# Attention's steps for prompt and stream: where projection, norms, maxima, stream chunks and divisions stand in the order

## The chip, the cores and the metric

The kernel runs on one core of a Trainium2 chip. The metric is the time of one execution on the device in microseconds. Comparisons rest on medians of several executions; the profile is one more execution, recorded by the hardware profiler.

## The reference, cut to what matters

One layer of a streaming encoder, for a prompt of 1024 positions and for 64 new positions of a running stream with 2048 past ones. Between the first projection and the mixture of experts stands this attention, with 16 heads of 64:

```
q = _rmsnorm(q.reshape(B, T, N_HEADS, HEAD_DIM), q_norm_g)
k = _rmsnorm(k.reshape(B, T, N_HEADS, HEAD_DIM), k_norm_g)
lf = log_sigmoid(f_logit + b_f)
c_all = cumsum(concatenate([lf_hist, lf]))
s = einsum('bqhd,bkhd->bhqk', q_blk, k) * scale
s = s + cq_blk - ckT
s = where(k_pos <= q_pos, s, NEG_INF)
p = softmax(s)
out = einsum('bhqk,bkhd->bqhd', p, v)
```

The keys and values after the norm are outputs too. The rest of the layer (recurrence, output projections, router, experts) isn't touched by the change.

## The kernel before

The function attend goes over eight pairs of heads: a loop of passes, and a last pass on its own. A pass i computes attention of pair i and at the same time projects pair i+1. All engines have a program of their own in order; semaphores tie them. The order of work is written out by hand in tables that all engines read alike.

A pass has NS = 24 steps, one for each block of 128 keys by up to 512 queries of the prompt. Four units (STEPS, UNITS) stand for the two heads by the two halves of the queries: steps 0 to 3 (head 0, queries 0 to 511), 4 to 11 (head 0, 512 to 1023), 12 to 15 and 16 to 23 (head 1). In step s TensorE computes the scores of step s+1 into st_ps (score, L1108 to L1113), and weighs the values with the exponents of step s into out_ps (weigh, L1128); ScalarE takes the exponent between them (L1331). After a unit's last step VectorE divides: a reciprocal of the sums, and a product (take_out, L1503 and L1504). out_ps has two buffers, used by units in turn.

Into each step, before weigh (part 0) and after it (part 1), these are put:

- project quarters: a quarter is two of eight k-slices of one tile of 128 positions, for q, k and v of the next pair: six matmuls (L101 to L103) into the one accumulator proj_ps. 36 quarters make nine tiles. After a tile ScalarE copies v and q, k away (take_tile, L1269 and L1270) and squares, VectorE sums the squares (L1429). QUARTERS says how many stand in each part of a step, for steps 0 to 11: three a step.
- the norm of the next pair: mean and reciprocal on VectorE (L1434, L1435), square root on ScalarE (L1286, then a small exponent that brings back the exponent's table), and products on VectorE in three parts of three tiles (L1444, L1445), after steps 12 to 15.
- qk0 and qk1: turns (transposes) of normed q and k of head 0 of the next pair, and head 1 of this one, two tiles each, into turn_ps; ScalarE copies them (L1291, L1292), VectorE makes the rest (L1456).
- max n: scores of one chunk into the one bank max_ps (L1052, L1055), reduced by VectorE (L1467). 24 for a pair; the first nine of the next pair stand at the end of a pass. rows u: the maxima of a unit are turned to rows (L1043), and ScalarE copies them; a unit's scores need them.
- the stream, in five chunks n: past (turn keys of the past, L1176), ss (scores, L1196 to L1202, here in proj_ps; maximum by VectorE L1527, exponent by ScalarE L1364), sp (turn of probabilities, L1209), sw (weighing, L1222), and at last the sum over chunks (L1542 to L1548, in the item sw of the last chunk) and o (turn of the result, L1233). qs turns the stream's q and k.
- on ScalarE, rounding of the next but one pair's weights (round_w, L1281; the other part by GpSimd, rest_w, L960). Three loads of weights per pair go through two buffers w_raw, issued by SyncE.

Turns share the two banks of turn_ps: each use takes the bank of its number's parity, and TensorE waits until the use two before is taken.

## Time and profile before

| | |
|---|---|
| time, median of 3 runs | 2785.89 us (2785.89, 2787.43, 2763.63) |
| profiled execution | 2765.4 us, span 2764.0 us |
| busy TensorE, weight load | 82%, 64% |
| busy VectorE, ScalarE, GpSimd | 47%, 40%, 8% |
| TensorE's granted clock, mean | 0.899 |

The span goes from the first to the last instruction. The clock is that which TensorE was granted, as a share of 2.4 GHz. Shares of busy time are means over stages that differ: the preparation, attention, two output projections with the recurrence between them, and the experts from about 1600 us on.

### The profile page before, as it was taken

Reading aid. Unit: us, or ns where it says so; the run is one execution under the profiler, and the core shown is the slowest. Engines: PE = TensorE matmul, PEld = TensorE weight load, DVE = VectorE, ACT = ScalarE, POOL = GpSimd, SP = SyncE. Lnnn points to the kernel's source line nnn. Section 1 sums busy time; section 2 is a strip of 40 time slices with the busy share of each in tenths; the row PEclk is TensorE's granted clock in tenths of the full one; section 3 lists DMA queues with packets and bytes.
Section 4 is the critical chain, followed back from the end, with each engine's and each line's share of the span. In section 5 each row is a group of like instructions: output and inputs, shape, how many; then the busy total and the mean of one; then the engine's idle time right before and its main releaser. Section 6 shows DMA issues by size and latency. Waiting matters only on the chain. (4 is left out here: it accounts for less than half of the span.)

```text
span 2764.0 us, 36120 instructions
## 1 busy us (share of the span) xinstructions
PE 2278.5 (82%) x11080; PEld 1767.2 (64%) x11080; DVE 1311.3 (47%) x1516; ACT 1107.2 (40%) x1491; POOL 216.3 (8%) x278
## 2 busy tenths in 40 slices
PE   4469788787979697789989968998944999999991
PEld 2456566565747474489978858994523777766660
DVE  4333444444343534421145553121143888888884
ACT  3223333333233333331146642111113777777770
POOL 0210111101010201000011110000002000000002
PEclk9779898898989797889999988999966999999995
DMA  2210201010111201041146543116006999999996
GB/s 84 64 40 9 71 24 55 24 55 24 55 39 40 58 6 56 2 124 38 30 136 188 174 135 111 46 30 226 1 15 246 368 385 388 388 381 380 385 344 235
DMA packets 207114, 377.28 MB, mean 136 GB/s; under 512 B 20508, under 2 KB 128200, under 8 KB 206968
## 3 DMA queue, kind: packets, MB, share of 16 engines
q1 hardware_dynamic: 184680, 302.07, 31.7%
q0 software_dynamic: 18784, 61.92, 7.1%
q10 hardware_dynamic: 3584, 12.58, 1.1%
q8 instruction: 20, 0.33, 0.0%
q14 instruction: 46, 0.38, 0.0%
HBM read 301.87 MB, written 74.66 MB: 136 GB/s over the span
## 5 line engine op out<-in xcount | busy, mean ns | idle before, releaser
L2110 DVE TENSOR_TENSOR e_w_lo<-e_raw,e_w_hi 128x2048 fp32r<-128x2048 f32 x192 | 437.9, 2290 | 96.5 <-ACT e_w_hi L2037 83.9
L2037 ACT CAST e_w_hi<-e_raw 128x2048 fp32r<-128x2048 f32 x192 | 367.6, 1917 | 95.4 <-DMA e_raw<-w_down_e 44.1
L101 PE MATMUL proj_ps<-w_qkv_hi,xh 128*128 128x384 f32 x544 | 212.5, 391 | 22.0 <-PEq L286 19.2
L1128 PE MATMUL out_ps<-mT 128*128 128x512 f32 (+3 forms) x384 | 191.6, 585 | 0.0
L103 PE MATMUL proj_ps<-w_qkv_hi,xl 128*128 128x384 f32 x544 | 185.8, 342 | 0.0
L102 PE MATMUL proj_ps<-w_qkv_lo,xh 128*128 128x384 f32 x544 | 185.6, 341 | 0.0
L1331 ACT ACTIVATE mT<-st_ps 128x512 f32<-128x512 f32 x192 | 93.5, 490 | 162.4 <-PE st_ps L1113 112.8
L1052 PE MATMUL max_ps<-qk_high 66*128 66x512 f32 (+1 forms) x192 | 87.4, 455 | 85.6 <-DVE neg_part L1467 63.3
L1467 DVE TENSOR_REDUCE neg_part<-max_ps 128x1 f32<-128x512 f32 (+3 forms) x128 | 75.5, 590 | 130.8 <-PE max_ps L1052 92.2
L101 PEld LDWEIGHTS proj_ps<-w_qkv_hi,xh 128*128 128x128 f32 x544 | 106.2, 195 | 48.2 <-issue 46.2
L1649 PE MATMUL m_prod<-m_w_o,mT 128*128 128x512 f32 (+1 forms) x288 | 127.6, 602 | 11.0 <-DMA m_w_o<-w_o 11.0
L1429 DVE TENSOR_REDUCE qk_rstd<-qk_squares 128x4 f32<-128x256 f32 x72 | 30.3, 420 | 208.5 <-ACT qk_squares L1276 208.5
L101 PE MATMUL e_gate_ps<-e_w_hi,e_xT_hi 128*96 128x512 f32 x256 | 105.6, 413 | 17.4 <-DVE e_w_lo L2110 10.4
L102 PEld LDWEIGHTS proj_ps<-w_qkv_lo,xh 128*128 128x128 f32 x544 | 105.6, 194 | 9.8 <-issue 7.5
L1052 PEld LDWEIGHTS max_ps<-qk_high 66*128 66x128 f32 x192 | 42.3, 220 | 108.5 <-issue 98.0
L101 PE MATMUL e_y_ps<-e_w_hi,e_hT_hi 128*96 128x512 f32 x256 | 103.3, 404 | 9.5 <-DVE e_hT_lo L2118 9.5
L1503 DVE RECIPROCAL out_T<-out_ps 64x512 f32<-64x512 f32 x32 | 107.4, 3355 | 7.0 <-DVE qk_cross L1456 2.4
L103 PEld LDWEIGHTS proj_ps<-w_qkv_hi,xl 128*128 128x128 f32 x544 | 104.6, 192 | 0.0
L1649 PEld LDWEIGHTS m_prod<-m_w_o,mT 128*128 128x128 f32 (+1 forms) x288 | 53.3, 188 | 79.7 <-issue 68.4
L103 PE MATMUL e_gate_ps<-e_w_hi,e_xT_lo 128*96 128x512 f32 x256 | 102.6, 401 | 0.0
L102 PE MATMUL e_gate_ps<-e_w_lo,e_xT_hi 128*96 128x512 f32 x256 | 102.3, 400 | 0.0
L1456 DVE TENSOR_TENSOR qk_cross<-turn_ps,qk_high 64x256 fp32r<-64x256 f32 x128 | 53.4, 417 | 100.9 <-ACT qk_cross L1292 98.6
(402 smaller groups left out, 5373.1 us busy)
## 6 DMA issues: line engine op xcount, KB each, us to landing
e_raw<-w_gate_e SPq DMA_DIRECT2D x64, 1024.0 KB, 13.5
e_raw<-w_up_e SPq DMA_DIRECT2D x64, 1024.0 KB, 13.6
e_raw<-w_down_e SPq DMA_DIRECT2D x64, 1024.0 KB, 12.0
slot_x<-zrows POOLq DMA_DIRECT2D x48, 440.0 KB, 6.4
e_x<-slot_x SPq DMA_DIRECT2D x33, 384.0 KB, 10.7
w_raw<-w_in SPq DMA_DIRECT2D x24, 512.0 KB, 4.7
slot_y<-e_y ACTq DMA_DIRECT2D x32, 384.0 KB, 6.1
slot_y<-zrows POOLq DMA_DIRECT2D x24, 352.0 KB, 9.6
```

The lines of the kernel that those rows point to most:

```text
L101: nc.tensor.matmul(out, a_hi, b_hi, start=start, stop=False)
L102: nc.tensor.matmul(out, a_hi, b_lo, start=False, stop=False)
L103: return nc.tensor.matmul(out, a_lo, b_hi, start=False, stop=stop)
L1052: last = te.matmul(max_ps[:, 0:w], high[0:HD + 2, h, 0, t * P:(t + 1) * P], high[0:HD + 2, h, 1, c0:c0 + w], start=True, stop=not diagonal)
L1128: te.matmul(out_ps[u % 2][:, q0 - c * BANK:BANK], v_one[:, j, h, :], probsT[s % 2][:, 0:q1 - q0], start=(j == 0), stop=(s == last_step(u)) ...
L1331: sc.activation(probsT[s % 2][:, 0:q1 - q0], st_ps[s % 2][:, 0:q1 - q0], ACT.Exp).then_inc(exp_ready, 1)
L1456: v.tensor_tensor(halves(cross[into, h, z, cols]), by_z[:, z, :, :], halves(high[0:HD, h, z, cols]), ALU.subtract).then_inc(cross_ready[h], 1)
L1467: v.tensor_reduce(out, max_ps[:, 0:w], X_AXIS, ALU.max, negate=True).then_inc(max_taken, 1)
L1503: chain(v.reciprocal(into, out_ps[u % 2][other, :]))
L1649: last = te.matmul(prod[0:rows(t), t % 2, c * BANK:(c + 1) * BANK], g.mT[:, k, t * P:t * P + rows(t)], w_o[:, k, c * BANK:(c + 1) * BANK], ...
L2037: sc.copy(w_hi[u][:, :], w.raw[c][:, :]).then_inc(wh_ready, 1)
L2110: v.tensor_tensor(w_lo[u][:, :], w.raw[c][:, :], w_hi[u][:, :], ALU.subtract).then_inc(wl_ready, 1)
```

## The change

- The 36 quarters stand in steps 3 to 16 instead of 0 to 11 (PROJECT).
- The norm of the next pair is made in two halves (HALVES: tiles 0 to 3 and 4 to 8), each with its mean, its square root and its return to the exponent's table, and its products in four parts (NORMS: 2, 2, 2 and 3 tiles). kv_ready counts parts, and the turns qk0 wait for their own part alone. The norms stand at steps 8 to 10 and 16 to 18.
- The items of SLOTS stand elsewhere: the stream's chunks go from step 4 to 20 instead of 11 to 22, their scores go into turn_ps as a further use of its banks instead of proj_ps, and ScalarE frees the bank after the exponent. Maxima keep another distance from the turns. Ten maxima of the next pair stand ahead instead of nine. The stream's sum is an item of its own.
- The division of a unit is made in four pieces of 128 queries, each placed as an item; the last unit's four stand together at the end of the pass.
- Rounding of weights goes from steps 13, 13, 15 to 18, 19, 21, and GpSimd's order of copies and rests follows.

```diff
-    QUARTERS = {0: (1, 2), 1: (1, 2), 2: (2, 1), 3: (1, 2)}
-    PROJECT_SLOTS = 12
-    W_AT = {13: (0, 1), 15: (2,)}
-    ROOT_AT, NORM_AT = 12, {13: 0, 14: 1, 15: 2}
-    NORM_PARTS = 3
+    PROJECT = {3: (1, 2), 4: (1, 2), 5: (1, 2), 6: (1, 1), 7: (1, 2), 8: (1, 1),
+               9: (1, 2), 10: (1, 1), 11: (1, 2), 12: (1, 2), 13: (1, 1), 14: (1, 2), 15: (1, 2), 16: (0, 1)}
+    HALVES, NORMS = ((0, 4), (4, NT)), ((0, 2), (2, 4), (4, 6), (6, NT))
...
-             13: ((("max", 23),), (("sp", 0), ("past", 1))), 14: ((("rows", 3),), (("ss", 1), ("sw", 0))),
...
+             16: ((("max", 1), ("sp", 3), ("out", 8)), (("mean", 1), ("out", 9))),
+             17: ((("max", 2), ("root", 1), ("out", 10)), (("sw", 3), ("ss", 4), ("out", 11))),
+             18: ((("max", 3), ("norm", 2)), (("sp", 4), ("norm", 3), ("w", 0))), 19: ((("qk0", 2),), (("rows", 0), ("w", 1))),
...
@@ GpSimd, a pass @@
                     load_c(i + 1, 0)
-                    if more:
-                        for n in range(3):
-                            rest_w(i + 2, n)
-                    pool.wait_ge(kv_ready, i + 2)
+                    copy_high(i + 1, 0, 0)
+                    pool.wait_ge(kv_ready, i * BATCHES + 2 * BATCHES)
...
                     take_v(i + 1, 0)
-                    for c in range(2):
-                        copy_high(i + 1, 0, c)
+                    if more:
+                        rest_w(i + 2, 0)
+                        rest_w(i + 2, 1)
...
                     load_c_stream(i + 1)
+                    copy_high(i + 1, 0, 1)
+                    if more:
+                        rest_w(i + 2, 2)
@@ TensorE @@
-                            if item == ("qk0", 0):
-                                pe.wait_ge(kv_ready, i + 2)
+                            if what == "qk0":
+                                pe.wait_ge(kv_ready, (i + 1) * BATCHES + n + 1)
...
+                            bank = bank_of(item)
...
-                                te.matmul(proj_ps[:, :], q_s[:, :], kT_past[:, cols], start=True, stop=False)
-                                te.matmul(proj_ps[:, :], which[:, :], c_past[:, cols], start=False, stop=True).then_inc(ss_ready, 1)
+                                te.matmul(turn_ps[:, bank, :], q_s[:, :], kT_past[:, cols], start=True, stop=False)
+                                te.matmul(turn_ps[:, bank, :], which[:, :], c_past[:, cols], start=False, stop=True).then_inc(turned, 1)
@@ ScalarE @@
+                            act.wait_ge(soft_ready, i * NP + n + 1)
+                            alone(act, g)
+                            act.sem_inc(turn_taken[bank], 1)
+                        elif what == "root":
+                            root(i + 1, n)
+                            sc.activation(warm[:, :], g.ident[:, 0:1], ACT.Exp).then_inc(chain_a, 1)
@@ VectorE @@
+                def norm(chain, p, n):
+
+                    t0, t1 = NORMS[n]
+                    dve.wait_ge(rstd_ready, p * 2 + n // 2 + 1)
+                    alone(dve, g)
+                    span = qk_sb[:, t0:t1, :, :]
+                    chain(v.tensor_tensor(span, span, rstd[:, t0:t1, :].unsqueeze(3).to_broadcast([P, t1 - t0, 4, HD]), ALU.mult))
+                    chain(v.tensor_tensor(span, span, gain[:, :, :].unsqueeze(1).to_broadcast([P, t1 - t0, 4, HD]), ALU.mult), kv_ready)
...
-                        into = out_T[mine, c * BANK:(c + 1) * BANK]
-                        chain(v.reciprocal(into, out_ps[u % 2][other, :]))
-                        chain(v.tensor_tensor(into, out_ps[u % 2][mine, :], into, ALU.mult), out_taken)
+                        n0, n1 = q * BANK // OUTS, (q + 1) * BANK // OUTS
+                        into = out_T[mine, c * BANK + n0:c * BANK + n1]
+                        chain(v.reciprocal(into, out_ps[u % 2][other, n0:n1]))
+                        chain(v.tensor_tensor(into, out_ps[u % 2][mine, n0:n1], into, ALU.mult), out_taken if q == OUTS - 1 else None)
```

VectorE at the mean of the next pair (in before, step 11; its square sums and reciprocal, then a maximum and the division of unit 1):

```order
L1434 TENSOR_SCALAR qk_rstd<-qk_rstd 128x36
L82 REGISTER_ALU
L1435 RECIPROCAL qk_rstd<-qk_rstd 128x36
L82 REGISTER_ALU
L1463 REGISTER_ALU
L1467 TENSOR_REDUCE neg_part<-max_ps 128x1
L1503 RECIPROCAL out_T<-out_ps 64x512
L82 REGISTER_ALU
L1504 TENSOR_TENSOR out_T<-out_ps,out_T 64x512
```

VectorE at the second mean in the changed kernel (steps 16 and 17, pieces of unit 2):

```order
L1440 TENSOR_SCALAR qk_rstd<-qk_rstd 128x20
L82 REGISTER_ALU
L1441 RECIPROCAL qk_rstd<-qk_rstd 128x20
L82 REGISTER_ALU
L1511 RECIPROCAL out_T<-out_ps 64x128
L82 REGISTER_ALU
L1512 TENSOR_TENSOR out_T<-out_ps,out_T 64x128
L82 REGISTER_ALU
L1467 REGISTER_ALU
L1471 TENSOR_REDUCE extra<-max_ps 128x1
L1511 RECIPROCAL out_T<-out_ps 64x128
```

The mean is over five tiles instead of nine, and pieces of a division stand behind it and on both sides of a maximum.

TensorE at the start of a pass, after the scores of step 0, in the kernel before (a maximum behind the first quarter):

```order
L1110 MATMUL st_ps<-qk_cross 128x384
L1113 MATMUL st_ps<-ident_bf,causal 128x128
L1244 ISA
L101 MATMUL proj_ps<-w_qkv_hi,xh 128x384
L102 MATMUL proj_ps<-w_qkv_lo,xh 128x384
L103 MATMUL proj_ps<-w_qkv_hi,xl 128x384
```

and the same place in the changed kernel, up to maximum 10 and the scores of step 2:

```order
L1115 MATMUL st_ps<-qk_cross 128x384
L1118 MATMUL st_ps<-ident_bf,causal 128x128
L1125 ISA
L1131 REGISTER_ALU
L1133 MATMUL out_ps<-mT 128x512
L1093 ISA
L1042 MATMUL turn_ps<-ident,qk_sb 64x128 x4
L1151 REGISTER_ALU
L1057 MATMUL max_ps<-qk_high 128x512
L1113 MATMUL st_ps<-qk_high 128x256
```

No quarter and no maximum stands ahead of the first weighing, and the turn of qk1 stands ahead of maximum 10.

VectorE at the end of a pass of the kernel before (copies of o, then the last division):

```order
L1553 COPY out_T<-turn_ps 64x64
L82 REGISTER_ALU
L1553 COPY out_T<-turn_ps 64x64
L82 REGISTER_ALU
L1503 RECIPROCAL out_T<-out_ps 64x512
L82 REGISTER_ALU
L1504 TENSOR_TENSOR out_T<-out_ps,out_T 64x512
L82 REGISTER_ALU
L1577 REGISTER_ALU
```

and of the changed kernel:

```order
L1565 COPY out_T<-turn_ps 64x64
L82 REGISTER_ALU
L1467 REGISTER_ALU
L1471 TENSOR_REDUCE neg_part<-max_ps 128x1
L1511 RECIPROCAL out_T<-out_ps 64x128
L82 REGISTER_ALU
L1512 TENSOR_TENSOR out_T<-out_ps,out_T 64x128
L82 REGISTER_ALU
L1511 RECIPROCAL out_T<-out_ps 64x128
```

Maximum 9 of the next pair is now taken ahead of the division, and the division goes on with three more pairs of a piece.

## Rows read from the trace of the kernel before

**Rows 1.** busy time by stretch: us, PE, PEld, DVE, ACT, POOL (instructions), clock, DMA, GB/s

```profile
464.50:509.10 44.60, 43.71 (x240) 37.33 (x238) 12.62 (x21) 13.47 (x36) 1.12 (x2) 1.00 0.00 0
509.10:538.50 29.40, 19.99 (x84) 11.89 (x83) 18.15 (x22) 14.68 (x27) 8.09 (x4) 0.83 0.20 55
538.50:574.20 35.70, 23.94 (x107) 14.85 (x105) 15.79 (x38) 10.28 (x24) 5.81 (x10) 0.80 0.19 51
445.40:574.20 128.80, 106.68 (x518) 79.70 (x518) 55.71 (x95) 45.76 (x102) 15.63 (x17) 0.88 0.15 42
1092.00:1106.10 14.10, 11.24 (x44) 6.34 (x44) 8.82 (x13) 4.22 (x9) 1.34 (x3) 0.73 0.29 92
1106.10:1174.00 67.90, 49.92 (x221) 30.23 (x220) 32.44 (x52) 21.76 (x49) 0.61 (x1) 0.88 0.00 1
```

**Rows 2.** TensorE's waits, 190 to 1174 us: us in total, times, longest

```profile
PE max_ps L1052 <- DVE neg_part L1467: 61.3, 45, 3.9
PE turn_ps L1209 <- ACT mT L1364: 28.5, 15, 3.8
PE turn_ps L1037 <- DVEq L84: 18.9, 7, 3.5
PE max_ps L1052 <- DVE extra L1467: 17.4, 8, 2.7
PE turn_ps L1176 <- DVEq L1522: 10.5, 7, 1.7
...
PE turn_ps L1037 <- DVEq L1522: 4.1, 8, 0.6
```

**Rows 3.** TensorE in order of time: start us, us, engine, line, operation

```profile
447.41 0.67 PE L101 MATMUL proj_ps<-w_qkv_hi,xh 128*128 128x384 f32 x1
...
449.48 0.52 PE L1052 MATMUL max_ps<-qk_high 66*128 66x384 f32 x1
...
474.58 0.33 PE L101 MATMUL proj_ps<-w_qkv_hi,xh 128*128 128x384 f32 x1
...
475.62 0.28 PE L1052 MATMUL max_ps<-qk_high 66*128 66x256 f32 x1
...
1154.56 1.10 PE L1196 MATMUL proj_ps<-mT,q_s 128*128 128x512 f32 x2
...
1156.00 1.16 PE L1222 MATMUL turn_ps<-mT 128*128 128x128 f32 x8
1156.92 0.48 PE L1108 MATMUL st_ps<-qk_high 67*128 67x512 f32 x1
```

**Rows 4.** VectorE's groups by line and shape: busy us, mean ns, idle before

```profile
L1503 DVE RECIPROCAL out_T<-out_ps 64x512 f32<-64x512 f32 x32 | 107.4, 3355 | 7.0 <-DVE qk_cross L1456 2.4 <-DVE out_T L1553 2.1 <-PE out_ps L1128 1.3
L1467 DVE TENSOR_REDUCE neg_part<-max_ps 128x1 f32<-128x512 f32 x77 | 53.1, 690 | 96.9 <-PE max_ps L1052 89.2 <-PE max_ps L1055 4.8 <-DVE out_T L1504 2.6
...
L1504 DVE TENSOR_TENSOR out_T<-out_ps,out_T 64x512 f32<-64x512 f32 x32 | 22.0, 689 | 1.1
...
L1435 DVE RECIPROCAL qk_rstd<-qk_rstd 128x36 f32<-128x36 f32 x7 | 2.6, 378 | 0.2
```

**Rows 5.** the norm's first product on qk_sb: ns min/median/max, first and last start

```profile
L1444 DVE TENSOR_TENSOR qk_sb<-qk_sb,qk_rstd x24: 957/959/2979, 156.4 to 1049.0; 128x768 f32<-128x768 f32 x24
```

**Rows 6.** VectorE in the prologue and ScalarE at the root, in order of time

```profile
156.41 0.96 DVE L1444 TENSOR_TENSOR qk_sb<-qk_sb,qk_rstd 128x768 f32<-128x768 f32 x1 [1.84 <-ACT qk_rstd L1286]
...
519.07 1.28 ACT L1286 ACT_TABLE_LOAD   x1
```

**Rows 7.** TensorE at the end of a pass, in order of time

```profile
561.78 0.47 PE L1052 MATMUL max_ps<-qk_high 66*128 66x512 f32 x1 [2.10 <-DVE extra L1467]
...
574.31 0.76 PE L1108 MATMUL st_ps<-qk_high 67*128 67x512 f32 x1 [0.48 <-issue]
```

**Rows 8.** DMA issues of a pass: KB each, median us to landing

```profile
w_raw<-w_in SPq DMA_DIRECT2D x3, 512.0 KB, 5.3
...
mT<-cache_k SPq DMA_DIRECT2D x1, 1024.0 KB, 5.8
```

More of the change, by code:

```diff
@@ L806, in attend @@
-    FIRST_MAXES = 9
-    later = lambda item: item[0] == "qk0" or item == ("rows", 0) or (item[0] == "max" and item[1] < FIRST_MAXES)
+             4: ((("out", 0),), (("past", 0), ("out", 1))), 5: ((("max", 12), ("out", 2)), (("ss", 0), ("out", 3))),
+             6: ((("max", 13), ("sp", 0)), (("past", 1),)), 7: ((("max", 14), ("sw", 0)), (("ss", 1),)),
+             8: ((("max", 15), ("sp", 1)), (("past", 2), ("mean", 0))), 9: ((("rows", 2), ("root", 0)), (("max", 16), ("ss", 2))),
+             10: ((("max", 17), ("norm", 0)), (("sw", 1), ("norm", 1))), 11: ((("max", 18), ("sp", 2)), (("qk0", 0),)),
@@ L808, in attend @@
+             20: ((("qk0", 3),), (("sw", 4),)), 21: ((("max", 4),), (("max", 5), ("w", 2))),
+             22: ((("max", 6),), (("max", 7), ("sum", 0))), 23: ((("max", 8), ("o", 0)), (("max", 9),))}
+    FIRST_MAXES = 10
+    NO_TURN = ("max", "out", "mean", "root", "norm", "w", "sum")
+    later = lambda item: item[0] in ("qk0", "mean", "root", "norm", "w") or item == ("rows", 0) or (item[0] == "max" and item[1] < FIRST_MAXES)
     items = lambda s, part, ahead: [e for e in SLOTS[s][part] if ahead or not later(e)]
@@ L811, in turns_of @@
     def turns_of(ahead):
-        order = [e for s in range(NS) for part in range(2) for e in items(s, part, ahead) if e[0] not in ("max", "ss")]
+        order = [e for s in range(NS) for part in range(2) for e in items(s, part, ahead) if e[0] not in NO_TURN]
         return {use: m for m, use in enumerate(order)}
@@ L1305, in _ @@
                     take_tile(0, t, (proj_ps, out_ps[1])[t % 2], first=True)
-                root(0)
+                for half in range(2):
+                    root(0, half)
                 for n in range(2):
@@ L1398, in step @@
                                 fill(item)
-                        if ahead and s == ROOT_AT:
-                            root(i + 1)
-                            sc.activation(warm[:, :], g.ident[:, 0:1], ACT.Exp).then_inc(chain_a, 1)
-                        if more and s in W_AT:
-                            for n in W_AT[s]:
-                                round_w(i + 2, n)
                 with act.Fori(0, PAIRS - 2) as i:
@@ L1557, in step @@
                     for s in range(NS):
[L1558 removed]
+                        counts = PROJECT[s] if ahead and s in PROJECT else (0, 0)
                         for part in range(2):
@@ L1565, in step @@
                                 fill(item)
-                            if part == 0 and s and STEPS[s - 1][0] != STEPS[s][0]:
-                                take_out(STEPS[s - 1][0])
-                        if ahead and s == PROJECT_SLOTS - 1:
-                            mean(chain, i + 1)
-                        if ahead and s in NORM_AT:
-                            norm_part(chain, i + 1, NORM_AT[s])
-                    take_out(3)
+                    for q in range(OUTS):
+                        take_out(3 * OUTS + q)
                     dve.sem_inc(pair_done, 1)
```

127 lines of the change are left out of this document (61 added, 66 removed), and 3 rows, old and new, of the table SLOTS.

## The prediction

> **What bounds the kernel now.** I read the busy times by stretch first. Attention's loop fills the span from about 190 to 1174 us: seven passes over head pairs that also project the next pair, and an eighth that doesn't. A pass takes 128.8 us [rows 1], and it falls in two unlike halves. In its clean part TensorE is busy 43.7 of 44.6 us at a granted clock of 1.00: a step (scores, three project quarters, maximum, weighing) is bound by TensorE there. In the 65.1 us of the last twelve steps TensorE is busy 20.0 of 29.4 and 23.9 of 35.7 us at clocks 0.83 and 0.80: nothing fills it, all the stream's work, the norms and the second head's roots stand here one after another. The waits of TensorE say on what [rows 2]: over the 984 us it waited 61.3 + 17.4 us for a maximum to be taken off max_ps, 28.5 us for the stream's softmax before its turn, 18.9 us for the norm, 10.5 + 4.1 us for a turn bank. These sum to 141 us, some 18 a pass. What a pass takes beyond that and its dense work is work at half clock.
>
> The change takes the nine quarters of steps 0 to 2 to steps 12 to 16 and starts the stream at step 4 instead of 11. Quarters then stand over most of the stream's waits; what is gained depends on what the stretches without projection (steps 17 to 23 and 0 to 2) then cost.
>
> **Steps 3 to 16, with projection.** The clean 44.6 us [rows 1] are nine steps (3 to 11) with 27 quarters, nine maxima, one rows item and one past item. The new fourteen steps have 36 quarters. A quarter is 1.04 us from its first matmul (474.58) to the row after it (475.62), at half clock 2.07 (447.41 to 449.48) [rows 3]. Added: 9 quarters, 9.4; five more scores and weighings of falling width, some 2.1 + 3.0; five maxima, 1.5; rows, 1.0; three past turns at 0.36 (an estimate from the same four-matmul turns), 1.1; four chunk scores at 1.44 (1154.56 to 1156.00), 5.8; four probability turns, 1.6; three chunk weighings at 0.92 (1156.00 to 1156.92), 2.8; two qk0 turns, 0.7 [rows 3] (the small ones are estimates from columns at that pace). That is 29.0, so 73.6 us of dense work.
> Waits that stay: in step 5 quarter 8 ends a tile and quarter 9 begins the next on the same proj_ps at once, with nothing between; ScalarE's two copies and their signals, 1.0. A chunk score is now in the same bank pair as the turns, and its turn of probabilities comes one half step later. The wait for this was 28.5 us in 15, 1.9 each [rows 2]; three times a quarter (1.04), a score and more lie between and hide it, at step 16 only 0.8 us does: 1.2. rows 3 stands right ahead of the score of unit 3: 1.0. Others, for the norm of step 10 and the banks, 1.2. Together 78 us. Here the division's pieces, one pair of table loads and the sums of squares lie under TensorE: VectorE is busy 55.7 us of a whole pass.
>
> **The division in four.** VectorE's 64x512 reciprocal takes 3.355 us and its 128x36 one 0.378 [rows 4], so 6.25 ns an element and 0.15 fixed. A 64x128 piece is then 0.95, its product about 0.28 (0.689 for 512), with the two chain waits 1.31; four are 5.25 against 4.1 before, +1.15 a unit. For units 0 and 1 TensorE has quarters to do meanwhile, cost nothing (without them 1.15 each). Unit 3's four stand together at the end of the pass (VectorE's order there) and lie on the path. Unit 2's pieces lie between the second mean and its norm (VectorE's order at the second mean). The Trainium skill (VectorE: DVE Perf Modes, "The TRN2 errata") says that the latency is paid once per instruction and advises tiles of 512 elements or more; its tensor_tensor formula, (N+151)/0.96 ns, would give 0.29 for the product of a piece, so the sum stays. The rule speaks against pieces, as the two reciprocal rows do.
>
> **Steps 0 to 2, without projection.** The eighth pass shows the same items without quarters: 14.1 us for steps 0 to 2 [rows 1], TensorE 11.2 busy at clock 0.73; maximum 10 waited there on the division. Maximum 9 now comes earlier, but then maximum 11 waits for 10's reduction, which stands behind the division and the cross copy, so nothing is won; the division is 1.15 longer. 15 us.
>
> **Steps 17 to 23, counted from E, the end of the last quarter.** Copies, square, sum 1.9; mean on 20 numbers 0.7; E+2.6. Root: between reciprocal and norm lay 1.84 us in the prologue [rows 6], with one table load of 1.28. But VectorE's own queue is later: after the mean it has three pieces (3.9), two maxima (0.69 at 512 wide [rows 4]; 1.2), a chunk copy and the tail's maxima (1.3), in all 6.4, so norm 2 starts at E+9. Its two products are 512 wide (0.64 each), norm 3's 0.96 each [rows 4, 5]: E+12.4. Turn qk0 3 needs norm 3 and the bank that VectorE frees after the cross copy: E+14; high is ready and maximum 4 starts at E+15. In a pass now, maximum 4 at 561.78 to the next pass's first score at 574.31 took 12.5 us [rows 7], with a rows item (1.9 at half clock) that the new one has not, and one maximum less (+1.5): 12.1 us. With the exponents' tail E+26.5 to 27; I take 26.5. The quarters of step 3 then begin at half clock, two of them: +2.
>
> **ScalarE, GpSimd and SyncE.** The root costs a pair of table loads, 1.28 each [rows 6]; the change makes it two pairs, +2.8 us of ScalarE. The first, at step 9, has three quarters over it and costs nothing; the second is parallel to VectorE's 6.4 us above. The Trainium skill (ScalarE: Activation LUTs, "Table sets: the hidden batching unit") says to batch by set and puts a switch at about 2.7 us with its drain; by that figure, an estimate, the two added switches would cost 5.3 a pass if they lay bare, 37 us in seven. The trace's load took 1.28 [rows 6]. The rounding of w goes from steps 13 and 15 to 18, 19 and 21. GpSimd starts the first rest at E+13.6, 2.5 us, and only then SyncE issues the third load (5.3 us [rows 8]), with keys and values to store and the past keys behind it in its queue: ScalarE rounds it at E+23, ahead of exp 23, and the sum chain holds TensorE until E+24.6 anyway. Hidden by 1.5 us; GpSimd's third rest then has until step 3. Prologue: TensorE turns after two tiles' norms, −2; one more maximum, 1.7: nothing.
>
> **The sum.** 15 + 78 + 26.5 + 2 = 121.5 against 128.8: −7.3, seven times −51. The eighth pass ran its steps 3 to 23 in 67.9 us [rows 1]. Dense work there is 73.6 − 37.6 − 1.2 (maxima and turns of the next pair) + 9 = 44, waits some 10, last division and store 6, so 60 to 62: −6 with the +1 of steps 0 to 2. In all −57. The profiled execution took 2765.4 us (span 2764.0), so 2708 us. The median of the three runs is 20 us higher (2785.9), and one of its runs, 2763.6, stands where the profiled one does; 2728 would be the same forecast against the median. Less than about 1% (28 us) can't be told from nothing in this kernel.
>
> **Bounds.** Gap-free dense pace and full clock in steps 3 to 16 would take off 4; maxima 4 to 9 at 1.2 instead of 1.5 to 2, and norm 2 ahead of the pieces' waits, 5: 112.5 a pass, −120. Above: every half step with a chunk waits the longest 3.8 [rows 2] four times, and sum chain and rest share time (a norm product of 0.96 took up to 2.98 [rows 5]), +8: 129.5 and no gain.
>
> **Rivals.**
> 1. *It works better* (0.18): the light stretches are shorter than I string them together, since I add chains from rows partly at half clock. 112 to 115 a pass, −100 to −125, 2640 to 2665. For it: dense work of a pass at full clock is about 100 us (73.6 and some 26). Against: in my 41.5 us of light steps TensorE's 26 are strung on VectorE's queue in two places.
> 2. *The gain is given back* (0.15): the waits only move. Seven steps of maxima with nothing over them cost what the norm and root waits did, 126 to 131 a pass, with the eighth −6: within 1%, 2740 to 2790. For it: 78.7 of 141 us of the waits are those of maxima, and the change keeps each of them.
> 3. *Slower* (0.09): the third load of w. ScalarE waits for it in step 21 and queued behind that wait are exp 23, then the next pass's first exps, for which TensorE waits. It is issued at E+16.5 with 1 MB to store and 1 MB of keys, soon 1 MB of values. Past E+24 each us counts; slower by over 1% needs E+37 or so, a landing 20 us after its issue against 5.3 now. All 3.6 MB at the pace of the past keys (1024 KB in 5.8 us [rows 8]) are 20 us, so it decides if the load shares evenly with all that stands behind it. Against: it is first in its queue. 2800 to 2830.
> By the Trainium skill (TensorE: Matmul & The Clock Gate) idling gates the clock; the trace agrees (0.80 and 0.83 where TensorE waited, 1.00 where it was busy), and a light stretch that stayed at half clock throughout would be rival 2, not a case of its own.
>
> **Chances.** The forecast (117 to 125 a pass) 0.58; its own range is 2677 to 2732. Faster by over 1%: 0.58 + 0.18 and little of rival 2, 0.77; same 0.14; slower 0.09. The range takes rival 1 and half of rival 2 in, and the 20 us between the profiled execution and the median: 2645 to 2762.
>
> **What would show it.** The pass 121 us; steps 3 to 16 with TensorE over 95% busy at clock 1.00 for 78 us; a reciprocal piece at 0.95 us; the norm's wait on TensorE in step 19 instead of 16; maxima 11 and 4 to 8 as the longest waits. Wrong I would be if ss and sp waits of 2 us stand in steps 5 to 16, if the wait for the third w is seen on ScalarE for over 2 us, or if the light stretch takes under 35 or over 50 us.

## The result, and the profile after

The changed kernel takes 2813.52 us (median of 20 runs, 2778.47 to 2825.09), the kernel before 2784.81 (20 runs, 2753.61 to 2796.95): ratio 1.0093, 95% interval [1.0068, 1.0118]. Ratios and intervals here and below leave out executions more than 1.5% above the fastest of the same kernel, so they are not exactly the quotient of the two medians. The forecast was 2708, range 2645 to 2762, faster. It is slower, though not by the full 1% that the text counted as slower.

The profiled executions differ alike: spans of 2790.1 and 2764.0 us, 26.1 apart. Nearly all of that lies in attention's loop. Counted from the first score of a pass to the first score of the next, the seven passes with projection take 929 us (185.2 to 1114.4) where they took 904 (188.3 to 1092.1), 132.7 a pass against 129.1. The eighth, from its first score to the last product of a division, takes 82.0 where it took 81.3. The loop begins 3.1 us earlier than before, and what stands behind attention gives these 3 us back.

The fourth pass of the changed kernel by stretch (steps 0 to 2, 3 to 16, 17 to 23, and the whole). Columns as in [rows 1]:

```profile
585.10:603.20 18.10, 12.60 (x41) 7.35 (x41) 8.61 (x16) 5.54 (x11) 0.61 (x1) 0.54 0.32 91
603.20:685.20 82.00, 74.67 (x403) 60.16 (x404) 32.29 (x65) 30.48 (x71) 1.72 (x3) 1.00 0.00 0
685.20:718.20 33.00, 21.27 (x77) 11.42 (x75) 19.07 (x42) 12.89 (x25) 12.74 (x13) 0.69 0.41 116
585.10:718.20 133.10, 108.53 (x519) 78.94 (x519) 59.97 (x123) 48.90 (x106) 15.07 (x17) 0.86 0.15 41
```

Read the idea first: the middle stretch is what was wanted, TensorE at clock 1.00 for 82 us and busy for 91% of it. Then the price: in the 51.1 us around it the clock is 0.54 and 0.69, and TensorE idles for a third of the time. The forecast had 15, 80 and 26.5 for the three; they are 18.1, 82.0 and 33.0. In the mean of the seven passes the same three groups of steps took 19.0, 73.5 and 36.6 us before and take 17.8, 82.2 and 32.8 now: the two outer groups gave back 5.0 us, and the middle one, with nine quarters and most of the stream more, took 8.6.

TensorE's waits over the loop, 190 to 1188 us (total, times, longest); they answer to [rows 2]:

```profile
PE max_ps L1057 <- DVE neg_part L1471: 63.6, 42, 5.1
PE turn_ps L1233 <- DVEq L84: 23.1, 7, 4.0
PE turn_ps L1042 <- DVEq L84: 14.7, 7, 2.6
PE proj_ps L101 <- ACT qk_sb L1270: 13.8, 15, 1.2
PE turn_ps L1209 <- ACT mT L1367: 13.7, 10, 2.3
PE st_ps L1113 <- ACT qk_high L1297: 12.0, 8, 1.5
PE out_ps L1133 <- ACT mT L1333: 10.1, 6, 1.7
PE turn_ps L1211 <- ACT mT L1367: 10.0, 7, 2.0
```

The wait for the stream's probabilities fell from 28.5 us to 23.7 only: 13.7 for the four large chunks (L1209), as meant, but 10.0 for the small last one (L1211), which stands in step 18, behind the quarters, and had no wait before. The norm's fell from 18.9 to 14.7. The maxima's went from 61.3 + 17.4 to 63.6 + 8.9, and one of 3.3 us a pass stands before the o turn (L1233), where there was one of 3.3 in the whole loop. Two waits come from things run closer together: 13.8 us for a projected tile to be copied, 12.0 for the rows ahead of a score. The 10.1 us in six before the first weighing of a pass (L1133) are new too: one in each of the first six passes.

VectorE's groups over the same time (busy us, mean ns, idle before); they answer to [rows 4]:

```profile
L1511 DVE RECIPROCAL out_T<-out_ps 64x128 f32<-64x128 f32 x124 | 118.5, 955 | 6.1 <-PE out_ps L1133 0.5
L1460 DVE TENSOR_TENSOR qk_cross<-turn_ps,qk_high 64x256 fp32r<-64x256 f32 x120 | 50.1, 417 | 129.6 <-ACT qk_cross L1293 106.6 <-issue 21.1
L1512 DVE TENSOR_TENSOR out_T<-out_ps,out_T 64x128 f32<-64x128 f32 x124 | 35.8, 289 | 4.3
```

A piece costs 0.955 + 0.289 us, as the two widths of [rows 4] had said. Where the pieces stand is the matter. VectorE, in order of time, from the end of the last quarter (685.05) to the norm's end, with some rows left out:

```profile
687.23 0.18 DVE L1440 TENSOR_SCALAR qk_rstd<-qk_rstd 128x20 f32<-128x20 f32 x1
687.44 0.28 DVE L1441 RECIPROCAL qk_rstd<-qk_rstd 128x20 f32<-128x20 f32 x1
687.87 0.95 DVE L1511 RECIPROCAL out_T<-out_ps 64x128 f32<-64x128 f32 x1
688.85 0.29 DVE L1512 TENSOR_TENSOR out_T<-out_ps,out_T 64x128 f32<-64x128 f32 x1
689.38 0.56 DVE L1471 TENSOR_REDUCE extra<-max_ps 128x1 f32<-128x384 f32 x1 [0.23 <-DVE out_T L1512]
689.97 0.95 DVE L1511 RECIPROCAL out_T<-out_ps 64x128 f32<-64x128 f32 x1
...
693.07 0.95 DVE L1511 RECIPROCAL out_T<-out_ps 64x128 f32<-64x128 f32 x1
694.05 0.29 DVE L1512 TENSOR_TENSOR out_T<-out_ps,out_T 64x128 f32<-64x128 f32 x1
694.68 0.69 DVE L1471 TENSOR_REDUCE extra<-max_ps 128x1 f32<-128x512 f32 x1 [0.34 <-DVE out_T L1512]
695.41 0.69 DVE L1449 TENSOR_TENSOR qk_sb<-qk_sb,qk_rstd 128x512 f32<-128x512 f32 x1
...
698.08 0.96 DVE L1450 TENSOR_TENSOR qk_sb<-qk_sb,qk_gain 128x768 f32<-128x768 f32 x1
```

The mean is ready at 687.72 and norm 2 starts at 695.41, 7.7 us later, with VectorE never idle for more than 0.43 us at a time. ScalarE had the root and both table loads done at 690.7: it isn't what the norm waits for. VectorE's own queue is.

### The profile page after: what moved, and what is told of

The parts are those of the page before. It is cut to its first block and busy times, and to the rows that moved or that the text cites. A ratio compares the mean times of both kernels' runs of the same rounds, so it can differ in the third digit from the quotient of the medians.

```text
span 2790.1 us, 36937 instructions
## 1 busy us (share of the span) xinstructions
PE 2275.7 (82%) x11080; PEld 1752.7 (63%) x11080; DVE 1349.3 (48%) x1740; ACT 1129.5 (40%) x1520; POOL 213.1 (8%) x278
## 5 line engine op out<-in xcount | busy, mean ns | idle before, releaser
L1133 PE MATMUL out_ps<-mT 128*128 128x512 f32 (+3 forms) x384 | 193.8, 591 | 10.9 <-ACT mT L1333 10.1
L1511 DVE RECIPROCAL out_T<-out_ps 64x128 f32<-64x128 f32 x128 | 122.3, 955 | 6.5 <-PE out_ps L1133 0.5
L102 PEld LDWEIGHTS proj_ps<-w_qkv_lo,xh 128*128 128x128 f32 x544 | 103.6, 190 | 13.8 <-issue 10.6
L1113 PE MATMUL st_ps<-qk_high 67*128 67x512 f32 x192 | 90.1, 469 | 16.7 <-ACT qk_high L1297 12.0
```

The source lines that it names most:

```text
L102: nc.tensor.matmul(out, a_hi, b_lo, start=False, stop=False)
L1113: te.matmul(out[:, 0:q1 - q0], high[0:HD + 3, h, 1, j * P:(j + 1) * P], high[0:HD + 3, h, 0, q0:q1], start=True, stop=False)
L1133: te.matmul(out_ps[u % 2][:, q0 - c * BANK:BANK], v_one[:, j, h, :], probsT[s % 2][:, 0:q1 - q0], start=(j == 0), stop=(s == last_step(u)) ...
L1511: chain(v.reciprocal(into, out_ps[u % 2][other, n0:n1]))
```

## The experiments

All ratios are to the kernel before, run on the same chip. "A pass" is the mean of the seven with projection; A, B and C are its steps 0 to 2, 3 to 16 and 17 to 23, by the starts of TensorE's scores. In the kernel before and in 3 and 6 the quarters and the stream stand in other steps, so their A, B and C compare with each other.

| kernel | ratio and interval | pass | A | B | C |
|---|---|---|---|---|---|
| before | 1 | 129.1 | 19.0 | 73.5 | 36.6 |
| changed | 1.0093 [1.0068, 1.0118] | 132.7 | 17.8 | 82.2 | 32.8 |
| 1 divisions whole | 0.9976 [0.9944, 1.0007] | 127.5 | 16.3 | 84.6 | 26.6 |
| 2 the same, longer loop | 0.9982 [0.994, 1.0024] | 128.9 | 16.8 | 85.5 | 26.6 |
| 3 before, longer loop | 1.001 [0.9981, 1.004] | 128.5 | 19.1 | 72.8 | 36.6 |
| 4 quarters over steps 0 to 16 | 0.9876 [0.9837, 0.9915] | 123.9 | 20.6 | 70.7 | 32.7 |
| 5 two pieces later | 1.0048 [1.003, 1.0067] | 129.7 | 17.7 | 82.7 | 29.3 |
| 6 before, divisions in four | 1.01 [1.0079, 1.0121] | 132.7 | 19.5 | 76.7 | 36.5 |
| 7 = 4, divisions whole | 0.9831 [0.9796, 0.9866] | 122.5 | 20.8 | 74.3 | 27.4 |
| 8 = 4, units 0 and 1 in pieces | 0.9712 [0.9666, 0.9758] | 119.3 | 20.4 | 71.0 | 27.9 |
| 9 units 0 and 1 in pieces | 0.9945 [0.9925, 0.9965] | 126.0 | 16.3 | 83.2 | 26.6 |
| 10 = 8, GpSimd's third rest earlier | 0.9764 [0.9718, 0.9809] | 119.0 | 20.9 | 71.0 | 27.1 |

**1. Divisions whole.** The change without its pieces; unit 2's division stands in step 16, ahead of the second mean.

```diff
-    OUTS = 4
+    OUTS = 1
-             16: ((("max", 1), ("sp", 3), ("out", 8)), (("mean", 1), ("out", 9))),
-             17: ((("max", 2), ("root", 1), ("out", 10)), (("sw", 3), ("ss", 4), ("out", 11))),
+             16: ((("max", 1), ("sp", 3), ("out", 2)), (("mean", 1),)),
+             17: ((("max", 2), ("root", 1)), (("sw", 3), ("ss", 4))),
```

> The changed kernel with each unit's division in one piece (out 0, 1, 2 where its first piece stood, the last at the end), all else as changed. Queue theory (the light stretch is longer than forecast because VectorE's own queue is the path there: pieces ahead of the second norm, a longer division at the end of a pass, and at the start of a pass its loop's code is fetched again): a pass of 133.1 us falls by 1.15 (last division) + some 3.5 (norm 2 starts at E+6.5 instead of E+10.2) + 1 (no fetch), to about 127.5, so ratio to the kernel before 0.993 to 0.998. Cover theory (the time is lost because steps 0 to 2 and 17 to 23 have no quarter over any wait, whatever VectorE does): norm 2 starts earlier, but the pass stays at 131 to 133 us, ratio 1.005 to 1.01.

2777.15 us, as the queue theory said. C falls by 6.1 us and A by 1.5. B rises by 2.4: TensorE's longest wait for a maximum there grows from 1.7 to 3.2 us, behind unit 1's whole division (4.1 us, in steps 12 and 13), and unit 2's lies ahead of the mean.

**2 and 3. The loop made longer.** In the changed kernel VectorE's loop branch ends at 591.13 and its next instruction starts at 594.06, though none of its semaphores was late; the profile puts the wait before the cross copy down to "issue". Six returns of the loop show 2.8 to 3.3 us there, in the kernel before 0.3. From branch to branch VectorE records 362 instructions (before 296), and the queue that brings instructions moved 78 packets in all (experiment 1: 47). Who ended the idle time before the cross copy, changed kernel, then experiment 1:

```profile
  ACT qk_cross L1293: 108.3, 55
  issue: 21.1, 6
```

```profile
  ACT qk_cross L1293: 104.5, 53
```

Both experiments add 66 empty instructions a pass to VectorE, 11 in each of steps 5 to 10, where it has time: to experiment 1 and to the kernel before.

```diff
+                        if ahead and s in (5, 6, 7, 8, 9, 10):
+                            for _ in range(11):
+                                alone(dve, g)
```

> As the first, with 66 semaphore increments on g.apart added to VectorE's loop, 11 in each of steps 5 to 10 where VectorE waits for squares: the loop is as long in instructions as in the changed kernel, the computation that of the first. Code theory (a longer loop is fetched again at its start): VectorE stands for 3.5 us of nothing before the first cross copy of a pass, as in the changed kernel, and a pass is 1 to 3 us longer than in the first. Otherwise the two are equal within 0.3 us a pass.

> The kernel before with the same 66 increments in VectorE's loop, in steps 5 to 10. Code theory: VectorE stands still for some 3.5 us at the start of a pass, where quarters cover TensorE for part of it; a pass 0 to 2 us longer. If the stall is not from the length of the loop, the pass stays at 128.8 us and no such idle time shows.

2783.02 and 2781.45 us. With experiment 1's loop the stall appeared at once (2.7 to 3.3 us at each return, 78 packets): pass +1.4, A 0.5 and B 0.9 of it, and no difference that the medians can tell. The kernel before, with as many recorded instructions as the changed one (362 from branch to branch, too), still returned in 0.3 us with 47 packets, so the count alone isn't the condition. The stall is real, but it is not the 26 us: 1.4 us in seven passes is some 10, an estimate for the changed kernel from experiments 1 and 2.

**4. Quarters over steps 0 to 16.** The 36 quarters two to a step (three in steps 0 and 1) over seventeen steps, instead of mostly three over fourteen.

```diff
-    PROJECT = {3: (1, 2), 4: (1, 2), 5: (1, 2), 6: (1, 1), 7: (1, 2), 8: (1, 1),
-               9: (1, 2), 10: (1, 1), 11: (1, 2), 12: (1, 2), 13: (1, 1), 14: (1, 2), 15: (1, 2), 16: (0, 1)}
+    PROJECT = {0: (1, 2), 1: (1, 2), 2: (1, 1), 3: (1, 1), ...
+               ... 15: (1, 1), 16: (1, 1)}
```

> The changed kernel with the 36 quarters over steps 0 to 16 (three in steps 0 and 1, two in each of the others) instead of 3 to 16. Cover theory: the eight quarters in steps 0 to 2 (8.3 us) go under waits that are there anyway (18.1 us for 8 us of work), steps 3 to 16 lose 8.3 us of bound work, steps 17 to 23 stay: a pass of 125 to 127, ratio 0.98 to 0.99. Queue theory alone: steps 0 to 2 are held by VectorE (division, fetch, cross copy) for 18 us in either case, and the pass also falls, by 5 to 8; told apart from the first by the light stretch, which must stay at 33 us here. If quarters in steps 3 to 16 were themselves covering the stream's waits, those waits come out and the pass stays over 130.

2750.67 us. Eight quarters in steps 0 to 2 lengthen A by 2.7 us only and shorten B by 11.5, where eight at 1.04 would be 8.3 [rows 3]: in A they replace waiting. C stays at 32.7, so what makes C long is something else. In this order of the rest, clearing steps 0 to 2 of quarters was the wrong way.

**5. Two pieces later.** Items out 10 and 11 from step 17 to steps 20 and 21, behind the norm.

```diff
-             17: ((("max", 2), ("root", 1), ("out", 10)), (("sw", 3), ("ss", 4), ("out", 11))),
+             17: ((("max", 2), ("root", 1)), (("sw", 3), ("ss", 4))),
-             20: ((("qk0", 3),), (("sw", 4),)), 21: ((("max", 4),), (("max", 5), ("w", 2))),
+             20: ((("qk0", 3),), (("sw", 4), ("out", 10))), 21: ((("max", 4),), (("max", 5), ("out", 11), ("w", 2))),
```

> The changed kernel with the last two of unit 2's four pieces (items 10 and 11) taken behind the norm's second half: in steps 20 and 21 instead of 17. They are 2 x (0.95 + 0.29) us on VectorE between the second mean and norm 2. Queue theory (what is late in steps 17 to 23 is VectorE's own queue ahead of norm 2, which starts at E+10.4): norm 2 starts some 2.6 us earlier, E+8, and steps 17 to 23 take 30.5 instead of 33.0 us, unless a piece in step 20 or 21 then holds a maximum; a pass 130.7 instead of 133.3, the kernel 15 to 18 us faster than the changed one, 2797, ratio to the kernel before 1.003. Root theory (ScalarE's root with its two table loads is what norm 2 waits for): norm 2 starts where it did, and the pass stays at 133.

2796.78 us, as the queue theory said. VectorE in the fourth pass, mean to norm:

```profile
675.61 0.28 DVE L1441 RECIPROCAL qk_rstd<-qk_rstd 128x20 f32<-128x20 f32 x1
...
680.38 0.68 DVE L1449 TENSOR_TENSOR qk_sb<-qk_sb,qk_rstd 128x512 f32<-128x512 f32 x1
```

Norm 2 starts 4.5 us behind the mean instead of 7.7, while the root is where it was. The root theory falls. C gives 3.4 us for 2.5 us of pieces moved.

**6. Before, divisions in four.** The one part done alone.

```diff
-                        into = out_T[mine, c * BANK:(c + 1) * BANK]
-                        chain(v.reciprocal(into, out_ps[u % 2][other, :]))
-                        chain(v.tensor_tensor(into, out_ps[u % 2][mine, :], into, ALU.mult), out_taken)
+                        for q in range(OUTS):
+                            n0, n1 = q * BANK // OUTS, (q + 1) * BANK // OUTS
+                            into = out_T[mine, c * BANK + n0:c * BANK + n1]
+                            chain(v.reciprocal(into, out_ps[u % 2][other, n0:n1]))
+                            chain(v.tensor_tensor(into, out_ps[u % 2][mine, n0:n1], into, ALU.mult), out_taken if q == OUTS - 1 else None)
```

> The kernel before with the division of each unit in four consecutive pieces, nothing else: the one part of the change done alone. By the rows each unit costs VectorE 1.15 us more. Theory of the prediction (the pieces lie under TensorE's work for the units with quarters over them, bare at the end of the pass and where a maximum stands behind them): 1.2 to 2.3 us a pass, 8 to 18 us in eight, ratio 1.003 to 1.007. Fetch theory (VectorE's loop becomes longer by 24 chained instructions and their waits, so that its return may cost 3 us as in the changed kernel, and a maximum stands right behind it in the kernel before): 4 to 5 us a pass, ratio 1.012; the trace then shows 3 us behind the loop's branch. Rival: no difference, ratio 1.000, if VectorE has the time in all four places.

2809.47 us, a pass 3.6 longer than before, where 1.2 to 2.3 was expected, and with no stall at the branch (0.3 us, 47 packets). So the result comes near the fetch theory's number for another reason. The norm, with unit 1's four pieces ahead of it, begins 76.8 us after the start of a pass instead of 75.2 (means of seven): that is 1.6 us, in line with the expected price. The other 2.0 come between there and the end of step 17, and C is as it was.

One suspect stands at that place: the norm's second product takes 2.25 us instead of 0.96 beside GpSimd's products for the rest of w. It is not new, though. The third pass of the kernel before, then the fourth of this one:

```profile
528.17 2.25 DVE L1444 TENSOR_TENSOR qk_sb<-qk_sb,qk_rstd 128x768 f32<-128x768 f32 x1 [0.24 <-DVE o_part L1535]
671.11 2.25 DVE L1445 TENSOR_TENSOR qk_sb<-qk_sb,qk_rstd 128x768 f32<-128x768 f32 x1 [0.24 <-DVE o_part L1538]
```

Three of seven passes of the kernel before have it, and six of seven here. From this product to the turn of qk0 0 the two passes run alike to 0.01 us (5.44 and 5.43), with the same wait of 3.5 us before the turn. They part behind it. From that turn to the next score, by stretch, with the same work on TensorE in both:

```profile
533.61:538.52 4.91, 4.91 (x17) 2.78 (x18) 2.26 (x3) 0.94 (x2) 2.56 (x2) 0.72 0.83 224
676.54:683.37 6.83, 6.83 (x18) 3.75 (x18) 4.04 (x7) 0.94 (x2) 2.56 (x2) 0.50 0.59 163
```

TensorE is busy throughout in both. In the kernel before its clock came back to full within the stretch (0.72 in the mean), here it stayed at half (0.50), and that is 1.9 us. Of the 3.6 us a pass, then, 1.6 are the pieces ahead of the norm, and of the other 2.0 nearly all is half clock in the pair of passes looked at. All six executions have a lower mean clock (0.889 to 0.895) than those of the kernel before beside them (0.902 and above). Why the clock stays down isn't shown.

**7 and 8. Both together.** Experiment 4 with every division whole, and with units 0 and 1 (under quarters) in four, units 2 and 3 whole. The lines of 8, beside the changed rows of steps 16 and 17 as in experiment 1:

```diff
-    OUTS = 4
+    OUTS = (4, 4, 1, 1)
+    OUT_PIECES = [(u, q) for u in range(4) for q in range(OUTS[u])]
```

> The changed kernel with the quarters over steps 0 to 16 (as in the cover experiment, ratio 0.9876) and with the division of every unit whole (as in the first experiment, ratio 0.9976). If the two gains add up (cover: A shorter net of B; whole: steps 17 to 23 at 27 instead of 33 us, no fetch at the loop's return), 5 us a pass less than the cover alone, minus the 3 us that a whole division of unit 1 costs in steps 12 and 13, where now one quarter a half step stands over it: 122 us a pass, 2735, ratio 0.982. Rival: with fewer quarters in each half step a whole division of 4.1 us is bare in steps 4 and 12 and 13: the pass stays at 124 to 126, ratio 0.988 to 0.99, no better than the cover alone.

> The changed kernel with the quarters over steps 0 to 16, units 0 and 1 divided in four pieces (under quarters), units 2 and 3 whole (unit 2 in step 16 ahead of the second mean, unit 3 at the pass's end). By the account of the stretches: steps 17 to 23 as with whole divisions (27 to 28 us instead of 33), steps 3 to 16 as in the cover experiment: 119 to 120 us a pass instead of 124, 2715 to 2720, ratio 0.977. Rival (the 5 us of steps 17 to 23 are of TensorE's half clock there and not of the pieces): 124 a pass, ratio 0.987 as the cover alone.

2741.03 and 2713.94 us, near what was expected of each. The gains add up for the most part: against the changed kernel experiment 4 gave 8.8 us a pass and experiment 9 (below) 6.7, and experiment 8 with both gives 13.4. C is 27.4 and 27.9, and pieces for units 0 and 1 take another 3.3 us out of B. Experiment 8 by stretch, fifth pass (steps 0 to 2, 3 to 16, 17 to 23):

```profile
664.10:685.40 21.30, 19.56 (x89) 15.86 (x89) 8.00 (x11) 6.40 (x14) 0.61 (x1) 0.79 0.27 77
685.40:756.70 71.30, 66.91 (x357) 53.13 (x356) 32.80 (x63) 29.15 (x68) 1.73 (x3) 0.98 0.00 0
756.70:784.50 27.80, 17.48 (x77) 9.92 (x75) 17.70 (x38) 12.57 (x25) 12.71 (x13) 0.84 0.48 134
```

The rival of 8, that C is long because of the clock and not of the pieces, falls: C is 5 us shorter, and its clock rises with it, 0.84 for 0.69.

**9. The change, units 2 and 3 whole.** As 8, with the change's own places for the quarters.

> The changed kernel with its own places for the quarters (steps 3 to 16), units 0 and 1 in four pieces, units 2 and 3 whole: only the pieces that have no quarters over them are undone. Account of the stretches: steps 3 to 16 stay at 81 to 82 us (pieces where quarters stand), steps 17 to 23 fall from 33 to 27.5, steps 0 to 2 from 18 to 15 (no 3 us of fetching at the loop's return, a division 1.15 shorter): 124 to 125 us a pass instead of 133, 2720 to 2735, ratio 0.979 to 0.984. That would put the change's loss on six of its sixteen pieces (unit 2's behind the second mean, unit 3's). Rival (the loss lies mainly in the uncovered maxima of steps 0 to 2 and 17 to 23, whatever the pieces): 127 to 129 a pass, ratio 0.993 to 1.0.

2763.63 us. A fell to 16.3 (expected 15) and C to 26.6 (27.5), but B did not stay: 83.2, 1.0 more than with unit 2 in pieces, whose whole division now lies ahead of the mean. A pass of 126.0 lies between the theory (124 to 125) and its rival (127 to 129), and the ratio, 0.9945, lies in the rival's range (0.993 to 1.0) and above the theory's (0.979 to 0.984). The theory's ratio was more than its own pass could give: 4 to 5 us a pass less than before is some 30 to 35 us in seven, about 0.988. So the pieces' part in C is shown, and more of the rest stays than the theory had. Its last stretch:

```profile
664.90:691.80 26.90, 17.75 (x76) 10.05 (x75) 15.37 (x36) 12.57 (x25) 12.69 (x13) 0.81 0.50 138
```

6.7 of the 11.2 us a pass between forecast and result are these eight pieces (of sixteen), with the slow return of the loop, which went with them (0.3 us here).

**10. GpSimd's third rest ahead of its loads.** In the changed kernel the first product of the stream's sum took long beside that rest; VectorE, then GpSimd:

```profile
711.94 1.74 DVE L1554 TENSOR_TENSOR exp_total<-exp_total,chunk_scale 128x5 f32<-128x5 f32 x1
```

```profile
711.29 2.36 POOL L963 TENSOR_TENSOR w_qkv_lo<-w_raw,w_qkv_hi 128x1024 fp32r<-128x1024 f32 x1
```

```diff
                     take_v_stream(i + 1)
+                    if more:
+                        rest_w(i + 2, 2)
                     load_past_v(i + 1)
                     load_c_stream(i + 1)
                     copy_high(i + 1, 0, 1)
-                    if more:
-                        rest_w(i + 2, 2)
```

> The mixed kernel (quarters over steps 0 to 16, units 0 and 1 in pieces, 2 and 3 whole) with GpSimd's third rest of w ahead of its loads of the past values and coefficients instead of behind them. In the mixed kernel VectorE's first product of the sum, 128x5, took 1.74 us beside that rest (657.87 beside 657.23 to 659.6) and the o turn on TensorE waited 3.45 us for it. Theory (VectorE's operation stands still while GpSimd's product runs): it takes 0.3, the o wait 2.0, a pass 1.4 us less, 10 us in all, 2704, ratio 0.968. Rival (the product's length has another cause, or the later loads of values are then late for unit 1's weighing): no change, 2714, or slower by up to 5 us a pass, 2750.

The product in experiments 8 and 10 (ns, min/median/max):

```profile
L1555 DVE TENSOR_TENSOR exp_total<-exp_total,chunk_scale x8: 154/1846/2250, 299.2 to 1093.9; 128x5 f32<-128x5 f32 x8
```

```profile
L1555 DVE TENSOR_TENSOR exp_total<-exp_total,chunk_scale x8: 155/258/690, 295.4 to 1089.9; 128x5 f32<-128x5 f32 x8
```

The mechanism holds: 0.26 us with the rest out of the way, 1.85 beside it, and TensorE's wait for o fell from 25.6 to 20.6 us in 8. C is 0.8 us shorter and A 0.5 longer. In the medians nothing shows (2715.07 and 2713.94; the two intervals of the ratio overlap): of the 1.4 us a pass expected, the trace has 0.3.

## Why the prediction was wrong

The forecast had 121.5 us a pass; it is 132.7. Three terms and the eighth pass were too low: A by 2.8 us, B by 2.2, C by 6.3, together 11.2 a pass and 78 in seven; the eighth was to gain 6 and lost 1. Less 2 us (the mean pass before was 129.1 and not 128.8) that is the whole distance of 83 from -57 to +26.

**The step that failed is "Steps 17 to 23, counted from E".** Its mechanism was right, its size wasn't. It named VectorE's queue between the second mean and norm 2 and priced it at 6.4 us; it was 7.7, since four of the reductions and copies in that queue also waited 0.2 to 0.4 us for the operation ahead of them. The places then slid further apart than the sum allowed for: norm 2 at E+10.4 (forecast 9), norm 3's end E+14 (12.4), turn qk0 3 at E+16.7 (14), maximum 4 at E+20 (15), the next score at E+33.1 (26.5; the text's own terms, 15 and 12.1, give 27.1). TensorE in that stretch, and ScalarE's rounding:

```profile
697.03 1.03 PE L1042 MATMUL turn_ps<-ident,qk_sb 128*64 128x128 f32 x4 [2.03 <-DVEq L84]
699.70 1.58 PE L1048 MATMUL turn_ps<-ident,extra 128*3 128x128 f32 x8
702.26 1.04 ACT L1281 CAST w_qkv_hi<-w_raw 128x1024 fp32r<-128x1024 f32 x1 [0.28 <-ACT qk_high L1297]
705.00 0.47 PE L1057 MATMUL max_ps<-qk_high 66*128 66x512 f32 x1 [0.88 <-ACT qk_cross L1293]
716.36 0.39 PE L1233 MATMUL turn_ps<-ident,o_s 128*64 128x128 f32 x1 [3.42 <-DVEq L84]
718.19 0.77 PE L1113 MATMUL st_ps<-qk_high 67*128 67x512 f32 x1 [0.32 <-issue]
```

The largest miss is the 5 us before maximum 4, and only 1.4 of it is there when norm 2 starts. Turn qk0 3 came 2.7 us behind norm 3's end and not 1.6, because the rows item of step 19 (699.70, 1.58 us) and a score stand ahead of it on TensorE: the text took that rows item off the stretch behind maximum 4 and put it nowhere. Then the forecast had one microsecond between the turn and the maximum, and it was 3.3: between them stood on ScalarE the rounding of the second w (1.04, at 702.26), an exponential (0.49) and the two copies (0.57, 0.36). The text asked about the third rounding's load only, and not what the second one holds up. From maximum 4 on, it took 1.1 us more than the 12.1 from [rows 7], and there the product beside GpSimd's rest has 1.5. Experiments 5 and 9 show what the delay was worth: with two of the pieces gone C is 29.3, with all of them 26.6, which is the forecast's number for a stretch with them in. The stretch gave back more than was taken out of VectorE's queue (3.4 us for 2.5), and its clock rose with each step (0.69, then 0.78 in experiment 5, 0.81 in 9); how much of the surplus the clock has wasn't measured apart.

**"Steps 0 to 2"** had 15, measured 17.8. The row that the term was built on, the eighth pass, stands outside the loops and lacks two things: the slow return of VectorE's loop (passes 2 to 7 begin with it) and a table load of 1.28 us ahead of ScalarE's first exponential (passes 1 to 6, at 586.55 in the fourth; the kernel before has it in the same six). The first weighing, fourth pass and eighth:

```profile
588.98 2.05 PE L1133 MATMUL out_ps<-mT 128*128 128x512 f32 x2 [1.67 <-ACT mT L1333]
...
1116.93 2.04 PE L1133 MATMUL out_ps<-mT 128*128 128x512 f32 x2 [0.29 <-issue]
```

The passes of the changed kernel tell the two apart, all with the last division in pieces: with neither, A takes 14.6 us (pass 8), with the load alone 16.4 (pass 1), with both 17.6 to 18.2 (passes 2 to 6), with the slow return alone 18.5 (pass 7). In experiments 1 and 9, without the slow return, it is 16.0 to 17.2 in the passes with the load and 14.5 and 14.8 in the seventh. So the forecast's 15 was right where neither stands. They don't add up: once the return is slow, VectorE is the later of the two, and TensorE's first maximum behind it waits 3.5 us in the fourth pass and 5.1 in the seventh. The return costs 1.6 us a pass on top of the load, some 10 in six, as estimated from experiments 1 and 2.

**"Steps 3 to 16"** had 78, and 80 with the half-clock start, and came out at 82.2. The half-clock start didn't happen: the first quarter of step 3 took 1.08 us (603.82 to 604.90), the price at full clock. So the term of 78 was 4 too low. In the fourth pass TensorE is busy for 74.7 us (forecast 73.6) and waits 7.3 (4.4): 2.0 us at projected tiles against 1.0, 2.1 at maxima, put at nothing, 1.7 of it at maximum 20 behind a piece, 1.5 at rows 3 (1.0), 1.3 at the fourth probability turn (1.2). Its conclusion holds: stream waits are hidden by quarters, and pieces of the division not only cost nothing there, they gain, since no maximum waits 4.1 us (B shorter by 1.4 us from experiment 1 to 9, by 3.3 from 7 to 8).

**The eighth pass** was to gain 6 and lost 0.7. By the same three groups it took 14.1, 43.6 and 23.6 us before and takes 14.6, 47.4 and 20.0: what steps 17 to 23 give, steps 3 to 16 take back, as the stream's chunks now stand there. The last division's pieces have 1.1 us of the last group. The text wanted 6 to 8 us less from the last two groups together, and they gave 0.

**Rivals and signs.** Rival 2, "the gain is given back", at 0.15, is nearest to what happened, and within its 1%, though 132.7 a pass and 2813 lie beyond its own 126 to 131 and 2790: of the maxima's 78.7 us 72.5 stayed, as it said, and the pieces came on top. The time itself falls into rival 3's 2800 to 2830, but by luck: the third load of w is not the cause. ScalarE waited 1.62 us for it (9.2 in six over the loop, the longest 1.8, under the 2 that the text named as a sign), and exp 23 behind it was in time:

```profile
706.70 1.04 ACT L1281 CAST w_qkv_hi<-w_raw 128x1024 fp32r<-128x1024 f32 x1 [1.62 <-DMA w_raw<-w_in]
709.20 0.28 ACT L1333 ACTIVATE mT<-st_ps 128x128 f32<-128x128 f32 x1 [1.46 <-PE st_ps L1118]
```

Its mechanism never got to decide. The rule of the Trainium skill (VectorE: DVE Perf Modes, "The TRN2 errata") that a fixed cost is paid per instruction was weighed and priced rightly per piece: a piece's reciprocal and product take 0.955 and 0.289 us, where the text had 0.95 and 0.28 and the page's formula 0.29 for the product. What was wrong was to think that this price is the whole cost of a piece that stands on the path. The half clock wasn't a case of its own, as the text said, but its one term in the forecast, 2 us at step 3, stood where the clock was full, and the light steps, at 0.54 and 0.69, had none. Of the text's signs of being wrong one came true: the light stretch, A and C together, took 50.6 us, over its 50. Steps 3 to 16 were 91% busy and not over 95%.

The change's idea is sound once it is put together otherwise: experiment 8 beats both kernels, 2713.94 us, 0.9712 [0.9666, 0.9758].

## What to carry to other kernels

Filler work on the bottleneck engine did most in this kernel where it was thinnest: try it one piece to a slot over the longest run of waiting steps before two to a slot over the middle. Cutting a long operation in pieces pays where another engine waits for what stands behind it in the same queue and the pieces leave room between them, and costs fixed price plus delay where that queue itself is the path. Quarters are not needed for the first: in the eighth pass, which has none, steps 3 to 16 took 47.4 us with pieces and 51.1 with whole divisions (experiment 1). Decide it for each place and not with one constant. When a queue is priced, walk every engine between the last late item and the next, as the 1.04 us rounding on ScalarE was missed by asking only whether its data came in time, and the 1.58 us rows item on TensorE by moving it out of one term and into none. And before a slow row is called the cause, look for it in the kernel before, in all its passes: the 2.25 us product of experiment 6 was there too.

## What the runs showed of the hardware

- A return of VectorE's loop took 0.3 us in the kernels with 296 to 344 recorded instructions from branch to branch and in experiment 3 with 362. It took 2.7 to 3.3 with 362 (the changed kernel, 4 and 5) and 380 (experiment 2), and in these the instruction queue moved 78 or 79 packets instead of 46 to 48. The Trainium skill (Runtime: NRT & Kernel Launch, "Instruction fetch mechanics") says that a taken branch to a target outside the two pages held forces a fetch. The trace agrees in kind, with 3 us as its size here. Why experiment 3 escaped it with 362 wasn't resolved; where the loop lies against the pages wasn't varied.
- A product of VectorE on 128x5 elements took 1.85 us beside GpSimd's tensor product and 0.26 without it (experiments 8 and 10), and one on 128x768 took 2.25 instead of 0.96. The Trainium skill (SBUF — State Buffer, "Who interferes with whom") says that a VectorE instruction with two inputs in SBUF contends with a GpSimd instruction that reads SBUF, and that the port pair they share is an exclusive lock. The trace agrees: 711.94 + 1.74 and 711.29 + 2.36 end within 0.03 us of each other.
- The same work on TensorE behind the same wait of 3.5 us took 4.91 us at a granted clock of 0.72 in one kernel and 6.83 at 0.50 in another (the kernel before and experiment 6).
- The six passes of ScalarE's loop (six branches recorded, seven for VectorE's) have a table load of 1.28 us ahead of ScalarE's first exponential, though an exponential in the pass before had brought the table back. The seventh and eighth, in ScalarE's code behind its loop, have none. TensorE's first weighing waited 1.67 us with it and 0.29 without.
